# Mixer output and routing in one stage, expert ring tiles in mixer buffers, another order of the expert loads, and norm sums of full width

**Trace summary.** One profiled execution on the slowest core, in us unless ns is written; L12 is line 12 of the kernel. 1 busy time (PEld: TensorE's weight loads), 2 busy tenths in 40 slices (PEclk: granted clock), 3 DMA queues, 4 the chain that ended last, 5 costly groups with the idle time before them and its releaser, 6 DMA issues. The chain is left out here.

```text
span 2091.2 us, 35164 instructions
## 1 busy us (share of the span) xinstructions
PE 1762.8 (84%) x14548; PEld 1143.6 (55%) x14548; DVE 636.8 (30%) x1256; ACT 383.4 (18%) x660; POOL 311.7 (15%) x368
## 2 busy tenths in 40 slices
PE   7999786999999888429999799979679999989770
PEld 6776535555555554216836699933555555555440
DVE  4418533111111010176415377642401111101014
ACT  3116311000000000033344244420110000000002
POOL 0000011112111111020002232131111112111102
PEclk9999895999999999769959799988779999999995
DMA  7104106799999999442201101123559999999973
GB/s 263 41 10 192 61 0 239 307 386 417 417 417 416 418 417 419 200 142 83 81 20 41 57 21 28 29 90 141 204 213 370 399 417 417 417 417 418 418 294 142
DMA packets 112372, 495.64 MB, mean 237 GB/s; under 512 B 34505, under 2 KB 37065, under 8 KB 61906
## 3 DMA queue, kind: packets, MB, share of 16 engines
q1 hardware_dynamic: 100050, 476.50, 57.1%
q0 software_dynamic: 12160, 16.83, 2.2%
HBM read 485.91 MB, written 30.41 MB: 247 GB/s over the span
## 5 line engine op out<-in xcount | busy, mean ns | idle before, releaser
L558 PE MATMUL psum_gate_e<-w_gate,x_T_e 128*64 128x256 f32 x2432 | 297.0, 402 | 45.9 <-DMA w_gate<-in_moe_w_gate 45.8
L571 PE MATMUL psum_y_e<-w_down,u_T_e 128*64 128x512 f32 x1216 | 275.0, 596 | 29.3 <-issue 29.3
L558 PE MATMUL psum_up_e<-w_up,x_T_e 128*64 128x256 f32 x2432 | 274.8, 379 | 0.0
L558 PEld LDWEIGHTS psum_gate_e<-w_gate,x_T_e 128*64 128x64 f32 x2432 | 178.1, 145 | 145.9 <-DMA w_gate<-in_moe_w_gate 50.4
L558 PEld LDWEIGHTS psum_up_e<-w_up,x_T_e 128*64 128x64 f32 x2432 | 201.6, 137 | 87.3 <-issue 32.5
L510 POOL DMA_INDIRECT y_dram<-y_e,slot_rows x76 | 77.2, 1016 | 800.8 <-DVE y_e L694 785.5
L571 PEld LDWEIGHTS psum_y_e<-w_down,u_T_e 128*64 128x64 f32 x1216 | 92.2, 136 | 167.1 <-issue 165.7
L650 ACT COPY x_T_e<-psum_xT_e 128x512 f32<-128x512 f32 x76 | 44.5, 585 | 661.3 <-PE psum_xT_e L550 661.3
L691 DVE COPY u_T_e<-psum_uT_e 128x256 f32<-128x256 f32 x76 | 32.3, 424 | 382.1 <-PE psum_uT_e L564 382.1
L694 DVE COPY y_e<-psum_y_e 128x512 f32<-128x512 f32 x76 | 52.5, 691 | 268.2 <-PE psum_y_e L571 268.2
L688 DVE TENSOR_TENSOR u_e<-silu_e,psum_up_e 128x256 f32<-128x256 f32 x76 | 32.0, 422 | 260.9 <-PE psum_up_e L558 260.9
(11 more groups left out here) (325 smaller groups left out, 2410.1 us busy)
## 6 DMA issues: line engine op xcount, KB each, us to landing
w_gate<-in_moe_w_gate SPq DMA_DIRECT2D x64, 2048.0 KB, 27.7
w_up<-in_moe_w_up SPq DMA_DIRECT2D x64, 2048.0 KB, 31.0
w_down<-in_moe_w_down SPq DMA_DIRECT2D x64, 2048.0 KB, 25.8
w_rwkv<-in_odd_w_rkv SPq DMA_DIRECT2D x10, 1024.0 KB, 5.1
pair_c<-y_dram SPq DMA_DIRECT2D x8, 1024.0 KB, 7.9
w_gate<-in_even_w_in SPq DMA_DIRECT2D x6, 1024.0 KB, 6.3
w_up<-in_even_w_in SPq DMA_DIRECT2D x6, 1024.0 KB, 10.6
w_out<-in_even_w_out SPq DMA_DIRECT2D x1, 4096.0 KB, 18.4
```

The lines of the kernel that those rows point to most:

```text
L558: mm = nc.tensor.matmul(bank[c * SLOTS:(c + 1) * SLOTS, 0:HALF], x_T[i][:, q, half * SLOTS:(half + 1) * SLOTS], w[:, k, c * HALF:(c + 1) * ...
L571: mm = nc.tensor.matmul(psum_y[i][c * SLOTS:(c + 1) * SLOTS, :], u_T[i][:, q, half * SLOTS:(half + 1) * SLOTS], w[:, k, c * 512:(c + 1) * ...
```

**Timings so far.**

| what | value |
|---|---|
| time, median of 3 (range) | 2093.47 us (2089.31 to 2094.78) |
| the profiled execution's own time | 2093.0 us |
| its span | 2091.2 us |
| PE busy | 1762.8 us, 84% |
| DVE, ACT, POOL busy | 636.8, 383.4, 311.7 us |
| mean granted clock of TensorE | 0.909 |
| bytes moved by DMA | 495.64 MB, mean 237 GB/s |
| the page's slices in the expert stages | up to 417 to 419 GB/s |

**Task.**

```python
h = layer_norm(ALPHA * x + mixed @ w_out, ln_g[layer, 0], ln_b[layer, 0])
scores = sigmoid(h @ router_w); sel = scores + router_b
grp_score = top_k(sel.reshape(n, 4, 8), 2)[0].sum(-1)       # the best of 4 groups
_, idx = top_k(where(in_best_group, sel, -inf), 2)          # two experts of that group
gate = scores[idx] / scores[idx].sum()
ffn = sum over the two of gate * ((silu(h @ w_gate[e]) * (h @ w_up[e])) @ w_down[e])
x = layer_norm(ALPHA * h + ffn, ln_g[layer, 1], ln_b[layer, 1])
# in the RWKV-7 mixer
kk = (k * k_k).reshape(heads); kk = kk / max(sqrt(sum(square(kk), -1)), 1e-12)
```

**Patch.** One stage takes the place of the projection stage and the routing stage. It uses two banks for turns and two for products, and goes by token blocks; choice and ranks go by two blocks at a time. The second and third tiles of the expert rings are views of mixer buffers (among them the two halves of `w_out`, the residual and the mixed features). The loads of position 1 and the first down tile are issued at the start of the merged stage, the second down tile after the last product. In the experts' stage the gate load of the next position goes ahead of the down load. In the RWKV front the norm sums go onto 128 partitions, in one run ahead of the low-rank products, with the squares made earlier and the root taken behind all of the "a" products.

```diff
-    c["head_ones"] = of_head.astype(np.float32)
+    c["head_ones"] = (np.arange(P + 2 * PAIRS)[None, :] % (2 * PAIRS) == i[:, None] // CHUNK).astype(np.float32)
...
-def moe_route(nc, m, layer):
...
 def moe_experts(nc, m, layer):
...
+            load("gate", FIRST_EXPERTS, gate_done)
             for position in range(FIRST_EXPERTS, N_EXPERTS):
-                load("gate", position, gate_done)
                 load("up", position, up_done)
+                if position + 1 < N_EXPERTS:
+                    load("gate", position + 1, gate_done)
                 load("down", position, down_done)
...
-def mixer_output(nc, m, layer, mixed_T, sources, residual):
+def mixer_route(nc, m, layer, mixed_T, sources, residual):
...
+            load_weight(sp, m, layer, "gate", 1, 1)
+            load_weight(sp, m, layer, "down", 0, 0)
+            load_weight(sp, m, layer, "up", 1, 1)
+            hidden = m.h_dram.rearrange("(t p) d -> t p d", p=P)
+            for t in range(NT):
+                sp.wait_ge(dve_finished, t + 1)
+                sp.wait_ge(pool_finished, t + 1)
+                sp.dma_start(hidden[t], m.stream[:, t, :]).then_inc(hidden_stored, 16)
+            sp.wait_ge(product_ready, 2 * NT)
+            load_weight(sp, m, layer, "down", 1, 1)
+            sp.wait_ge(hidden_stored, 16 * NT)
...
+            pe.wait_ge(m.w_out_loaded, 16 * (layer + 1))
+            source(0)
+            source(1)
+            project(0)
+            source(2)
+            project(1)
+            turn("hidden", 0)
+            source(3)
+            project(2)
+            pe.wait_ge(router_loaded, 32)
+            turn("hidden", 1)
+            logits(0)
+            project(3, (0,))
+            logits(1)
+            project(3, (1,))
+            pe.wait_ge(chosen_ready, 1)
+            rank(0)
+            rank(1)
+            turn("hidden", 2)
+            logits(2)
+            turn("hidden", 3)
+            logits(3)
+            list_of(0)
+            list_of(1)
+            pe.wait_ge(chosen_ready, 2)
+            rank(2)
+            rank(3)
+            list_of(2)
+            list_of(3).then_inc(list_summed, 1)
...
+            # VectorE
+            add(0)
+            shift(0)
+            finish(0)
+            add(1)
+            copy("hidden", 0)
+            source(3)
+            shift(1)
+            finish(1)
+            pre_free(2)
+            add(2)
+            copy("hidden", 1)
+            shift(2)
+            finish(2)
+            dve.wait_ge(router_loaded, 32)
+            choose(0)
+            pre_free(3)
+            add(3)
+            shift(3)
+            copy("hidden", 2)
+            finish(3)
+            place(0)
+            copy("hidden", 3)
+            choose(1)
+            place(1)
...
 def rwkv_front(...):
...
-        square = kk_T
+        square = product
...
+            for f in range(KD):
+                pe.wait_ge(square_ready, f + 1)
+                mm = nc.tensor.matmul(psum_norm[:], head_ones[:, 2 * PAIRS - 2 * f:2 * PAIRS - 2 * f + P], square[:, f, :], start=(f == 0), stop=(f == KD - 1))
+            mm.then_inc(norm_summed, 1)
...
             for i in range(2 * NT):
                 ...
                 nc.tensor.matmul(bank[:], tanh_w[0:LORA_W + 1, t * P:(t + 1) * P], low_out[0:LORA_W + 1, 0, half * 512:(half + 1) * 512],
                                  start=True, stop=True).then_inc(unit_done, 1)
-                pe.wait_ge(square_ready, i + 1)
-                mm = nc.tensor.matmul(psum_norm[heads, :], head_ones[:, i, :], square[:, i, :], start=(i == 0), stop=(i == KD - 1))
-            mm.then_inc(norm_summed, 1)
...
             for f in range(KD):
                 take("a", f)
-                if f == 3:
-                    act.wait_ge(norm_summed, 1)
-                    nc.scalar.activation(norm, psum_norm[heads, :], ACT.Sqrt).then_inc(norm_ready, 1)
+            act.wait_ge(norm_summed, 1)
+            nc.scalar.activation(norm, psum_norm[heads, :], ACT.Sqrt).then_inc(norm_ready, 1)
```

More of the change, by code:

```diff
@@ L422, in load_weight @@
     tile = m.w[part][position % DEEP]
-    engine.dma_start(tile[:].rearrange("p (h k) n -> p h (k n)", h=2), rows).then_inc(m.w_loaded[part][position % DEEP], 16)
+    engine.dma_start(tile.rearrange("p (h k) n -> p h (k n)", h=2), rows).then_inc(m.w_loaded[part][position % DEEP], 16)
 def moe_experts(nc, m, layer):
@@ L494, in repeat @@
                     rows = m.a[f"moe_w_{part}"][layer, e].rearrange("(h p k) n -> p h (k n)", h=2, p=P)
-                    sp.dma_start(m.w[part][0][:].rearrange("p (h k) n -> p h (k n)", h=2), rows).then_inc(again_weights, 16)
+                    sp.dma_start(m.w[part][0].rearrange("p (h k) n -> p h (k n)", h=2), rows).then_inc(again_weights, 16)
             again(sp, repeat)
@@ L1210, in mixer_output @@
         pool_multiplied, pool_finished, dve_multiplied, dve_finished = sem("pool_multiplied"), sem("pool_finished"), sem("dve_multiplied"), sem("dve_finished")
+        router_loaded, hidden_stored, rows_empty, logits_ready, scores_ready = sem("router_loaded"), sem("hidden_stored"), sem("rows_empty"), sem("logits"), sem("scores")
+        chosen_ready, entries_ready, rank_ready, totals_ready, has_slot_ready = sem("chosen"), sem("entries"), sem("rank"), sem("totals"), sem("has_slot")
+        list_summed, lists_ready, slots_copied, over_ready, over_summed = sem("list_summed"), sem("lists"), sem("slots_copied"), sem("over"), sem("over_summed")
+        has_rank_ready, order_summed, warm_set = sem("has_rank"), sem("order"), sem("warm")
+        turning = [("source", 0), ("source", 1), ("source", 2), ("hidden", 0), ("source", 3), ("hidden", 1), ("hidden", 2), ("hidden", 3)]
+        if sources is None:
+            turning = [u for u in turning if u[0] == "hidden"]
+        turn_at = {u: n for n, u in enumerate(turning)}
+        BATCH = 2
         block = ctx.enter_context(nc.Block())
@@ L1224, in _, with turn @@
+            load_weight(sp, m, layer, "down", 1, 1)
+            sp.wait_ge(hidden_stored, 16 * NT)
         @block.tensor
         def _(pe):
-            def turn(t):
+            def turn(kind, t):
+                u = turn_at[kind, t]
+                if kind == "hidden":
+                    pe.wait_ge(dve_finished, t + 1)
+                    pe.wait_ge(pool_finished, t + 1)
                 for half in range(2):
-                    n = 2 * t + half
-                    if n >= 4:
-                        pe.wait_ge(copied_dve if half else copied_act, t - 1)
+                    if u >= 1:
+                        pe.wait_ge(copied_dve if half else copied_act, u)
@@ L1231, in turn @@
                     for q in range(4):
                         k = 4 * half + q
-                        tr = nc.tensor.transpose(banks[n % 4][:, q * P:(q + 1) * P], sources[:, t, k * P:(k + 1) * P], m.ident[:])
+                        tr = nc.tensor.transpose(turn_banks[half][:, q * P:(q + 1) * P], m.stream[:, t, k * P:(k + 1) * P], m.ident[:])
                     tr.then_inc(transposed, 1)
-            pe.wait_ge(m.w_out_loaded, 16 * (layer + 1))
-            if sources is not None:
-                turn(0)
@@ L1239, in _, with source, project @@
-            for t in range(NT):
+            def source(t):
                 if sources is not None:
-                    if t + 1 < NT:
-                        turn(t + 1)
-                    pe.wait_ge(copied_act, t + 1)
-                    pe.wait_ge(copied_dve, t + 1)
-                if t >= 2:
-                    pe.wait_ge(added, 2 * (t - 1))
-                for half in range(2):
+                    turn("source", t)
+            def project(t, halves=(0, 1)):
+                if sources is not None:
+                    pe.wait_ge(copied_act, turn_at["source", t] + 1)
+                    pe.wait_ge(copied_dve, turn_at["source", t] + 1)
+                for half in halves:
+                    if t >= 1:
+                        pe.wait_ge(added, 2 * (t - 1) + half + 1)
@@ L1248, in _, with logits @@
                     for k in range(KD):
-                        mm = nc.tensor.matmul(out_banks[2 * (t % 2) + half][:], mixed_T[:, k, t * P:(t + 1) * P], m.w_out[:, k, half * 512:(half + 1) * 512],
+                        mm = nc.tensor.matmul(out_banks[half][:], mixed_T[:, k, t * P:(t + 1) * P], m.w_out[:, k, half * 512:(half + 1) * 512],
                                               start=(k == 0), stop=(k == KD - 1))
                     mm.then_inc(product_ready, 1)
+            def logits(t):
+                pe.wait_ge(copied_act, turn_at["hidden", t] + 1)
+                pe.wait_ge(copied_dve, turn_at["hidden", t] + 1)
+                if t == BATCH:
+                    pe.wait_ge(scores_ready, 1)
+                for k in range(KD):
+                    mm = nc.tensor.matmul(psum_logits[:, t, :], hidden_T[:, k, t * P:(t + 1) * P], router_w[:, k, :], start=(k == 0), stop=(k == KD - 1))
+                mm.then_inc(logits_ready, 1)
```

(154 more changed lines are left out.)

315 lines of the change are left out of this document (101 added, 214 removed).

**Forecast.** The prediction took a serial chain between projection and experts, then the experts' weight traffic, to bound the kernel. Gains of 22 (merged stage), 14 (load order) and 10 us (norm sums), 46 in all, gave 2093 to 2047 us, range 2026 to 2070.

**Outcome.**

| | before | after |
|---|---|---|
| median of 4 runs | 2094.06 us | 2027.63 us |
| range | 2089.31 to 2094.78 us | 2024.64 to 2028.51 us |
| span of the profiled execution | 2091.2 us | 2025.3 us |
| its mean granted clock | 0.909 | 0.929 |

What follows compares the result with a forecast made beforehand.

Steps and rivals of the forecast that it cites:

- Merged stage: Between projection and experts: hidden turns, logits and first choice taken off the serial chain, about 11 us per layer, 22 in all.
- 35 us from the last projection product to the experts: Work counted as left behind the last projection: norm, turn, copy, logits, half the choosing and list, rank, place, copies, gathers.
- a projection longer by 9: In the projection: the moved turns and logits lengthen it by 9 us.
- Early fetch: Earlier weight issues alone give nothing, as the prefetched tiles had landed before the experts began.
- Order of the loads: Experts: next gate before down fills part of 12 us idle DMA, leaves less behind last load; 7 us per layer, 14 in all.
- Norm sums: RWKV front, 1053 to 1081: 28 us at clock 0.53 would need 15 at full clock; counted as 10 us gain.
- may drop it anyway: RWKV front: the low-rank products after the norm sums, with only 65 rows, may drop the clock; so 10 us counted.
- the width and the grouping: RWKV front: norm sums at full width and put together may keep the clock up; 10 us for both.
- the way to a slower kernel: VectorE's first choice before an add, and down tile 2 behind gate 3, stall TensorE 15 us more per layer: 2102 us; slower 0.02.

**Why the prediction was right in direction and range, and where it missed.**

**The main causes.** The 66 us are three effects. Undoing them one at a time measures two: with the old norm sums of the RWKV front put back the kernel took 2052.25 us (24.6 us more than the 2027.63 of the change), with the old order of the expert loads 2046.19 us (18.6 us more). The third, the merged stage, is read from the traces, 10.7 us in layer 0 and 12.9 in layer 1. The merged stage with neither of the others bears it out only in part: two of its four runs took 2069.17 and 2071.95 us, about 25 us less than before, the other two 2053.88 and 2052.6.

**Merged stage: about 11 us per layer were forecast; measured 10.7 and 12.9.** The forecast was 35 us from the last projection product to the experts and a projection longer by 9. In layer 0 the trace has 35.7 us (54.6 before) and 8.2 us. The turns, logits and choice of the first two blocks went under the projection. There TensorE's own work sets the time and not the chain of VectorE steps, and the ranks and lists of these blocks are done while VectorE still works on the other two.

**Early fetch: nothing was forecast, and nothing that shows was measured.** With the three weight tiles issued only after the projection the kernel took 2027.94 us against 2027.63.

**Order of the loads: 7 us per layer were forecast; measured 9.3.** The forecast put part of it on idle DMA early in the stage being filled and part on less work behind the last load. About 5 us of idle DMA were filled (the mean busy share of the 16 DMA engines in the first 60 us of the experts went from 0.77 to 0.85), but the time from the stage's first load to the end of its traffic only went from about 495 us (360.5 to 856) to about 493 us (349.8 to 843), so little of that reached the end. Most came behind the last load: before, the DMA share fell to 0.08 at 856 us and TensorE ended at 867.8; after, traffic ended at about 843 us and TensorE at 848.0. TensorE asks for the next gate tile ahead of the present down tile, and with the old order it waited for gates alone, 22.6 us in layer 0 in 9 waits. The waits of TensorE before, and the end of its stage:

```profile
PE psum_gate_e L558 <- DMA w_gate<-in_moe_w_gate: 22.6, 9, 4.3
```

```profile
848.24 6.18 PE L558 MATMUL psum_gate_e<-w_gate,x_T_e 128*64 128x256 f32 x32 [3.91 <-DMA w_gate<-in_moe_w_gate]
...
864.17 3.65 PE L571 MATMUL psum_y_e<-w_down,u_T_e 128*64 128x512 f32 x16 [0.56 <-issue]
```

The new order did not make these waits less in sum: after the change they are 23.0 us, in 20 waits for all three kinds of tile. It made them short. A wait of 3.91 us was followed by a gate product of 6.18 us, at a granted clock of 0.50 (the lower of the two levels, 1.2 GHz) from 850 to 852 us, where one without such a wait takes 3.67. With the new order no wait for a load in this stage was over 2.1 us, and from 820 to 850 us the clock was 1.00. The Trainium skill, TensorE: Matmul & The Clock Gate, section HAM oscillation, says that a wait for DMA between bursts of matmuls makes the clock fall to half, so that the next burst starts cold; these lines agree. With the old order put back alone, TensorE was busy 461.83 us in layer 0's experts, with the new one 456.30 for the same 3268 matmuls; the other 4.6 us are short pauses ahead of down products that now fall within a wait for a load.

**Norm sums: 10 us were forecast; measured 24.6. This is the step that failed.** The norm sums are the eight matmuls that add up the squares of each head. The prediction had the right place and the right means, the clock, but it priced only the 28 us from 1053 to 1081, at 13 us, and took 3 of them off because the low-rank products with 65 rows "may drop it anyway". They did not: in the kernel with the change they run at 1.00 (1038 to 1052 us). The term should have been the whole stretch from the last key product to the decay products, 45.2 us before, nearly all of it at half clock, against 21.1 us at full. Two pieces were left out. One is the wait for the first square, most of which lies ahead of 1053:

```profile
1053.72 1.03 PE L1503 MATMUL psum_norm<-kk_T,head_ones_f 128*16 128x512 f32 x2 [2.23 <-ACT kk_T L1600]
```

The other is the "a" products behind 1081, which went on at half clock, 14.02 us where the changed kernel takes 7.13:

```profile
1081.00:1095.00 14.00, 14.00 (x17) 5.16 (x16) 3.69 (x2) 7.81 (x10) 0.00 (x0) 0.50 0.00 0
```

The decay products then lost 1.8 us more before the clock was back (9.18 against 7.41 us).

The forecast also named the width and the grouping in one breath, and only the runs tell them apart. With the width alone taken back the kernel took 2025.94 us, the same as with the change. With wide sums, one behind each low-rank product and each square made just ahead of its sum, as before, it took 2035.7 us. With both old it took 2052.25. What happens is this, as the traces show it: in the old place TensorE waits 2.23 us for the first square, and the clock falls from 1.00 to 0.50. With sums of 128 columns it was back by about 5 us later; with sums of 16 columns between products of 65 rows it stayed at half for the rest of the low-rank products and the "a" products, and came back only in the decay products. Whether the wait alone starts it, or the mix of products that follows has a share, is open: narrow sums in the old place without the wait were not run.

The Trainium skill, TensorE: Matmul & The Clock Gate, Part 1, says that the clock is set by how busy TensorE has been lately. Read with the busy time that the profile prints, this does not foretell the stretch above, in which TensorE was busy for 14.00 of 14 us at half clock; the measurement decides.

**The sum.** 22 + 14 + 10 us were forecast, 46 in all; measured were 23.6 in the traces for the merged stage, and 18.6 and 24.6 by undoing the other two. The 2027.63 us lie only 1.6 us inside the fast edge of the range, 2026 us: that the range still held them, with one term too small by more than a factor of two, was luck. Of the way to a slower kernel, VectorE's choice in front of an add and a down tile queued behind a gate tile, only part showed. The down products did wait for their tiles, 12.2 us in layer 0 where before they waited for none, but the waits for gate tiles fell from 22.6 to 4.6 us. TensorE's waits in the projection of layer 0 grew by 2.8 us, 2.6 of them for VectorE, but these came before the first choice began. The 2102 us given for that way do not follow from what was named: 2 times 15 us on top of 2047 is 2077, and 2087 with the 10 us of the norm sums lost as well.

**What to carry to other kernels.**

Order the loads of a ring as the consuming engine asks for the tiles, and look at what is left to do when the last byte has landed: that was worth 9 us per stage here, although the traffic itself was the limit and the waits for it were as long in sum as before. Where TensorE is busy at half clock, price the whole stretch until the clock is back, and look at a wait ahead of it and at the shape of the matmuls behind that: making the operands early and the sums in one run took all of the 24.6 us back, wide sums in the old place two thirds of it. A fetch that had already landed in time gives nothing when it is made earlier.

**What the runs showed of the hardware.**

TensorE stayed at half clock (0.50) for some 44 us of the kernel before while it was busy nearly all of the time, first with matmuls of 16 columns between matmuls of 65 rows, then with matmuls of 64 rows and 128 columns. Neither shape alone does this: the same narrow matmuls in one run behind dense work kept 1.00, in 7.04 us, and so did the products of 65 and 64 rows behind them, in 7.13 us each.

The waits ahead differ. A wait of 2.23 us in the RWKV front was followed by half clock in every trace that has it, and with wide sums a wait of 1.37 us at 1.00 was not.

The kernel with the merged stage alone had two levels, 2053 and 2070 us, with mean clocks of 0.920 and 0.912. The kernel before had the same kind of outlier in later runs: 2076.53 and 2080.68 us with clocks of 0.919 and 0.918, against 2091 us and more at 0.907 to 0.910 in the others. The 8 timed runs of the change and of the change with narrow sums all lie within 7 us. That a stretch that hangs on whether the clock comes back makes a kernel's time jump by some 15 us is a guess; no faster run was traced.
